# Two slabs' low parts moved to GpSimd, and high parts first in four projection steps

**Profiler page.** How to read it: one execution, slowest core, us unless ns; L and a number is a source line. 1 busy time by engine, 2 the same in 40 slices (tenths; PEclk the granted TensorE clock), 3 DMA queues, 4 the chain that set the end, 5 groups by cost and what they waited for, 6 DMA issues and landing times. The chain is left out here.

```text
span 573.0 us, 8665 instructions; the slowest of 8 cores (568.9 to 573.0 us)
## 1 busy us (share of the span) xinstructions
PE 554.2 (97%) x3340; PEld 508.7 (89%) x3340; DVE 421.0 (73%) x627; ACT 286.1 (50%) x422; POOL 107.6 (19%) x80
## 2 busy tenths in 40 slices
PE   6999999999999999999999999999999999999992
PEld 5999999778999989989988989989988888888882
DVE  3687682996435787585788677787369989999997
ACT  4554422685531262263264254253276768787771
POOL 2000620005134007006007007008302200000000
PEclk9999999999999999999999999999999999999997
DMA  8976773999223147348248338247539999977952
GB/s 214 253 209 203 263 178 98 259 315 305 76 75 101 38 127 251 130 127 268 75 136 247 90 129 273 77 117 237 195 98 300 345 297 315 337 269 224 273 203 73
DMA packets 32585, 111.75 MB, mean 195 GB/s; under 512 B 3888, under 2 KB 6336, under 8 KB 32160
## 3 DMA queue, kind: packets, MB, share of 16 engines
q1 hardware_dynamic: 30240, 102.32, 56.3%
q0 software_dynamic: 2304, 8.88, 6.1%
HBM read 110.13 MB, written 1.05 MB: 194 GB/s over the span
## 5 line engine op out<-in xcount | busy, mean ns | idle before, releaser
L894 ACT CAST slab_hi<-raw 128x1024 fp32r<-128x1024 f32 (+2 forms) x134 | 126.2, 955 | 70.0 <-PE banks L679 46.0
L1060 DVE TENSOR_TENSOR slab_lo<-raw,slab_hi 128x1024 fp32r<-128x1024 f32 (+2 forms) x106 | 112.1, 1070 | 21.7 <-ACT slab_hi L894 12.0
L679 PE MATMUL banks<-slab_hi,x_hi 128*128 128x512 f32 (+3 forms) x330 | 124.6, 378 | 2.6 <-DVE x_lo L1055 1.5
L679 PE MATMUL banks<-x_hi,slab_hi 128*128 128x384 f32 (+1 forms) x512 | 121.1, 312 | 1.4 <-POOL slab_lo L640 1.3
L679 PE MATMUL banks<-slab_hi,x_lo 128*128 128x512 f32 (+3 forms) x330 | 121.5, 368 | 0.0
L679 PE MATMUL banks<-slab_lo,x_hi 128*128 128x512 f32 (+3 forms) x330 | 121.0, 367 | 0.0
L679 PE MATMUL banks<-x_hi,slab_lo 128*128 128x384 f32 (+1 forms) x512 | 119.2, 309 | 0.0
L679 PE MATMUL banks<-x_lo,slab_hi 128*128 128x384 f32 (+1 forms) x512 | 119.2, 309 | 0.0
L640 POOL TENSOR_TENSOR slab_lo<-raw,slab_hi 128x1024 fp32r<-128x1024 f32 x28 | 67.8, 2440 | 247.5 <-ACT slab_hi L894 247.4
L679 PEld LDWEIGHTS banks<-x_hi,slab_hi 128*128 128x128 f32 x512 | 79.8, 188 | 2.9 <-POOL slab_lo L640 2.1
L679 PEld LDWEIGHTS banks<-x_hi,slab_lo 128*128 128x128 f32 x512 | 79.3, 188 | 0.0
(11 more groups left out here) (208 smaller groups left out, 738.2 us busy)
## 6 DMA issues: line engine op xcount, KB each, us to landing
raw<-in_w_slabs SPq DMA_DIRECT2D x117, 512.0 KB, 5.7
x_home<-in_w_slabs SPq DMA_DIRECT2D x33, 512.0 KB, 10.6
row<-in_w_slabs SPq DMA_DIRECT2D x13, 512.0 KB, 6.5
raw<-in_x_t SPq DMA_DIRECT2D x11, 512.0 KB, 5.3
masks_band<-in_w_slabs SPq DMA_DIRECT2D x9, 512.0 KB, 11.3
bias_row<-in_b_rows POOLq DMA_DIRECT2D x13, 256.0 KB, 7.1
row<-in_x_t SPq DMA_DIRECT2D x4, 512.0 KB, 7.4
raw<-in_w_first SPq DMA_DIRECT2D x12, 164.0 KB, 4.3
```

Of the source, the lines that this page charges most:

```text
L679: last = nc.tensor.matmul(o, ll if p == 2 else lh, rl if p == 1 else rh, start=first and p == 0 and opens, stop=final and p == 2 and closes)
L894: last = nc.scalar.copy(h, raw_of(n)[:, at])
L1060: last = nc.vector.tensor_tensor(l, raw_of(n)[:, at], f(h), ALU.subtract)
```

**Old kernel.**

| what | value |
|---|---|
| median of 3 runs (lowest to highest) | 574.99 us (574.88 to 575.23) |
| profiled execution: time, span of its slowest core | 574.76 us, 573.0 us |
| spans of the 8 cores | 568.9 to 573.0 us |
| granted TensorE clock, all cores | 0.991 to 0.994 |
| TensorE busy | 554.2 us (97%) |
| VectorE busy | 421.0 us (73%) |
| ScalarE busy | 286.1 us (50%) |
| GpSimd busy | 107.6 us (19%) |
| low part of one slab on VectorE, mean | 1,070 ns (raw of x's home: 1,230 ns) |
| low part of one slab on GpSimd, mean | 2,440 ns |

**Reference program.**

```python
proj = x @ w_in + b_in                      # x (1024, 2048), D_IN = 7,880 columns
qa, ka, va, ga, qb, kb, vb, gb, qi, ki, wi = jnp.split(proj, SPLIT_IDX, axis=-1)
ya = chunk_relpos_attention(qa, ka, va, rel_bias)          # group A, 8 heads
qi, ki = apply_rope(qi, ...), apply_rope(ki, ...)          # index queries and keys
dots = jnp.einsum('bqhd,bsd->bqhs', qib, k_idx) * (D_IDX ** -0.5)
score = jnp.einsum('bqh,bqhs->bqs', wib * (H_IDX ** -0.5), jax.nn.relu(dots))
yb = indexed_sparse_attention(qb, kb, vb, qi, ki, wi, topk)  # group B, the best 256 keys by score
y = jnp.concatenate([ya * jax.nn.silu(ga), yb * jax.nn.silu(gb)], axis=-1) @ w_out
ple = jax.nn.sigmoid(x @ w_pg + b_pg) * (p_i @ w_ple)
return layer_norm(ALPHA * x + y + ple, ln_g, ln_b)
```

**Modification.** In steps 0 to 3 of the first stage, TensorE no longer waits for the low part of x at the beginning of the step: it waits for the high part of x (and the weights' low part), does the two products of the high part for all tiles, then waits for the low part of x and does the third product for all tiles. Besides, GpSimd instead of VectorE makes the low part of slab 4 of QA0 and slab 4 of GA0. The products and their number are the same.

```diff
+HIGH_FIRST = 4
@@ def pool_splits(n):
-    return kind(b) in "KV"
+    return kind(b) in "KV" or n in (FIRST_SLAB["QA0"] + 4, FIRST_SLAB["GA0"] + 4)
@@ def first(k):
-                if k:
+                if k >= HIGH_FIRST:
                     wait_lo(pe, 2 * k + 1)
+                elif k:
+                    pe.wait_ge(hi_ok, 2 * k + 2)
+                    wait_lo(pe, 2 * k)
                 else:
...
-                    wait_lo(pe, 1)
+                    pe.wait_ge(hi_ok, 2)
+                tiles = []
                 for t in range(EARLY // P if k == 0 else 0, KEY_TILES):
...
-                    last = product3([(bank[t][:, 0:w], *x, *(part[:, 0:w] for part in first_weights(k)), True, True)], k == 0, k == KT - 1)
-                    if k == KT - 1 and t == KEY_TILES // 2 - 1:
-                        last.then_inc(first_half, 1)
+                    tiles.append((bank[t][:, 0:w], *x, *(part[:, 0:w] for part in first_weights(k))))
+                if k < HIGH_FIRST:
+                    for o, xh, _, wh, wl in tiles:
+                        nc.tensor.matmul(o, xh, wh, start=k == 0, stop=False)
+                        nc.tensor.matmul(o, xh, wl, start=False, stop=False)
+                    wait_lo(pe, 2 * k + 1)
+                    for o, _, xl, wh, _ in tiles:
+                        last = nc.tensor.matmul(o, xl, wh, start=False, stop=False)
+                else:
+                    for t, tile in enumerate(tiles):
+                        last = product3([(*tile, True, True)], False, k == KT - 1)
+                        if k == KT - 1 and t == KEY_TILES // 2 - 1:
+                            last.then_inc(first_half, 1)
                 last.then_inc(slab_used, 2)
```

**Forecast.** The prediction took the kernel to be bound by TensorE, busy for 97% of the span where the change acts. High parts first 0, slab wait 0 and dots' wait -0.3 us gave 574.7 us, between 573.6 and 575.6 us.

**Outcome.** Change in run time: +0.88%.

The kernel became slower: the median is 579.36 us (578.65 to 582.37) against 574.99 us, 4.4 us between the medians; the ratio of the means is 1.0088, with a 95% interval of 1.0068 to 1.0107. The experiments stand beside runs of the kernel before on the same chip (median 573.08 us), and their times leave out the executions in which some cores showed a granted clock of about 0.95 or less and took 12 us or more longer, so that two are left for the idle product. The profiled execution after took 580.86 us, its slowest core (core 3) 579.0 us.

What follows compares the result with a forecast made beforehand.

Steps and rivals of the forecast that it cites:

- GpSimd's help: Wide blocks: GpSimd making two slabs, about 2.4 us each, relieves VectorE by about 1.2 us in each block.
- the dots' wait: Wide blocks: TensorE's wait of 0.3 us should go through VectorE's relief, giving -0.3 us.
- TensorE's wait of 1.1 us: Beside the rotation: it is for slab 3 of QA0; GpSimd takes slab 4, so the wait stays.
- the zero: Beside the rotation in QA0: the wait of 1.1 us for slab 3 stays, so it adds 0 us.
- the strongest way to the other side: Rotation and slab 3: memory hindrance makes them up to 2.4 us later, time 577 us; chance of slower by over 0.2%: 0.08.
- High products first: First stage: a lead of at most an estimated 1.4 us is lost at the fifth and seventh steps, so worth 0.
- the lead: First stage: from the second step TensorE runs ahead by an estimated 1.4 us at most, lost at later waits.
- The expected 1.3 us: Fifth step of the first stage: TensorE's lead turns into a wait of about 1.3 us for the low part of x.

Runs made afterwards that it cites:

- the idle product: Kernel before, with GpSimd also multiplying a free 128x1024 f32 tile by itself at the two slab places; 578.44 and 578.79 us against 573.08 us.

**Why the prediction was wrong.**

The main cause of the 4.4 us: while GpSimd made the low part of slab 4 in the blocks QA0 and GA0, a VectorE operation with two inputs in SBUF (the memory that holds the kernel's tiles; TensorE's results, the banks, lie in PSUM) stood still, 2.18 us each time, and VectorE's slab 3, for which TensorE was waiting, came that much later. With the two slabs on GpSimd as the only change, the kernel took 577.93 to 580.90 us against a median of 573.08 us for the kernel before on the same chip, a ratio of 1.0101 (1.0067 to 1.0135); with the high products first as the only change, 573.54 us, 1.0018 (1.0001 to 1.0034). A product on GpSimd that nobody waits for, at the same two places and with VectorE still making every slab, cost as much (578.44 and 578.79 us), and a fill there, which reads nothing, cost nothing (573.49 us, 1.0001 with 0.9979 to 1.0023).

- *GpSimd's help relieves VectorE by about 1.2 us in each wide block, and TensorE's wait of 0.3 us for the index scores (the dots' wait) goes.* This is the step that failed. The 0.3 us did go, but the relief was worked out as if the two engines ran side by side. A slab on GpSimd spares VectorE 1.22 us and stops it for 2.18 us, so VectorE is about 1 us worse off for each, and the first time that is beside the rotation, where TensorE already waited for it. (The 1.2 us are right: the 1,070 ns for a slab on VectorE in the table before are a mean that mixes in 23 narrower tiles, and the 83 slabs of 128x1024 took 1,221 ns each on average.)
- *TensorE's wait of 1.1 us beside the rotation of the index queries is for slab 3 of QA0 and stays, as GpSimd takes slab 4, so it adds nothing.* The place was right, the zero was not: the wait grew from 1.14 to 3.32 us, by the 2.18 us that the rotation's operation lost. In GA0 a wait of 1.55 us came up where there was none, since there slab 3 itself was stopped.
- *If the engines hinder each other on the memory, slab 3 comes up to one GpSimd slab (2.4 us) later and the time is 577 us*, given as the strongest way to the other side, with a chance of 0.08 for slower. The mechanism was the one that happened; it was priced for one place and at one clock. There were two places (3.32 + 1.55 - 1.14 - 0.3 = 3.4 us), and behind the first wait the clock fell to 1.2 GHz on seven of the eight cores, which goes with a further 1.2 to 1.4 us there. Together that is 4.6 to 4.8 us; with the slabs as the only change the mean span of the cores rose from 570.02 to 574.77 us.
- *High products first is worth 0, for the fifth step of the first stage waits for its low part anyway.* This held for the slowest core, within 0.5 us: the lead ended in a wait at the fifth step, 4.88 us in the changed kernel. The expected 1.3 us was too small for it, as the arrival of x varies from core to core: on this core ScalarE, waiting for the transfer, began on the fifth step's x at 23.25 us, on core 6 at 18.65 us. Three of the eight cores did not wait there at all, and with this part as the only change the average core gained 0.35 us, of which the metric shows nothing.

The trace of the kernel before had shown the price. There GpSimd splits a K slab while VectorE rotates the index keys, behind the evacuations of the first stage; VectorE's timeline, then GpSimd's:

```profile
67.47 1.29 DVE L1097 TENSOR_TENSOR kv_b<-banks,block_row 128x512 f32<-128x512 f32 x2
...
70.10 2.62 DVE L552 TENSOR_TENSOR gate_rows<-masks_band,y_prob 128x256 f32<-128x256 f32 x1
72.75 0.42 DVE L553 TENSOR_TENSOR masks_band<-masks_band,y_prob 128x256 f32<-128x256 f32 x1
```

```profile
65.12 4.78 POOL L640 TENSOR_TENSOR slab_lo<-row,slab_hi 128x1024 fp32r<-128x1024 f32 x2 [1.71 <-ACT slab_hi L894]
69.85 2.59 POOL L640 TENSOR_TENSOR slab_lo<-raw,slab_hi 128x1024 fp32r<-128x1024 f32 x1
```

Two operations of one shape, 2.62 and 0.42 us, and the long one ends 0.28 us after GpSimd's. It cost nothing there, since TensorE was not waiting for the rotation. VectorE's evacuations of the first stage (65.77 to 69.1 us), which read one operand from PSUM, ran at full pace under the pair of GpSimd slabs before it: two of 128x512 took 1.29 us, and later, with GpSimd idle of slabs, one took 0.68 or 0.69 us.

The Trainium skill states this rule on the page "SBUF — State Buffer", section "SBUF: two separate sides": VectorE and GpSimd share one pair of ports, and a VectorE operation with two SBUF inputs and a GpSimd operation that reads SBUF exclude each other for the whole instruction of the one that starts first. These traces agree: 2.60 us instead of 0.42 under a reading operation that had started 0.23 us earlier, 0.42 us under the fill, and a GpSimd product of 2.96 instead of 2.00 us where VectorE had started first.

Two things stay open: why one core of eight kept its full clock after the same wait (core 6 of the changed kernel, 3.33 us, and core 4 with the slabs as the only change, 3.32 us), and what the two slabs would cost at a place where VectorE has no operation with two SBUF inputs, which was not tried.

**What to carry to other kernels.**

Before moving a tensor-tensor operation from VectorE to GpSimd, look at what VectorE does in that time: if its operations read two operands from SBUF, almost all of GpSimd's duration (here 2.2 of 2.4 us) can be taken from VectorE, and where another engine waits for VectorE the move loses as long as that is more than what it spares (1.2 us). Beside operations that take an operand from PSUM it cost VectorE nothing here, as under the first K slabs, where VectorE evacuated the first stage. Rows of one shape with two durations in the trace at hand (0.42 and 2.62 us) can tell it in advance, even where they cost nothing yet.

**What the runs showed of the hardware.**

An operation of GpSimd that only writes SBUF (a fill of 128x1024, 0.95 us) left VectorE's operations with two SBUF inputs at 0.42 us (128x256) and 1.22 us (128x1024). A wait of TensorE costs more than its length where the clock falls behind it: after 3.32 us of standing the granted clock was 0.50 (1.2 GHz) between 119 and 121 us on the slowest core, and the cores with this drop lost 1.2 to 1.4 us more than core 6, which had the same wait without it.
